# A decoder layer on one core: the first eight modulation chunks as column-grouped matmuls from 2 MB transfers

### What does this kernel compute?

```python
mod = jax.nn.silu(c) @ w_ada[l] + b_ada[l]          # (1, 2048) @ (2048, 9*2048)
sh1, sc1, g1, sh2, sc2, g2, sh3, sc3, g3 = jnp.split(mod, 9, axis=-1)
h = modulate(rms_norm(x, norm_ffn1[l]), sh1, sc1)   # x: 256 x 2048
x = x + 0.5 * g1[:, None, :] * swiglu(h, w1_gate[l], w1_up[l], w1_down[l])
...
# inside token mixing: 15 blocks of 32 tokens, two groups, flattened, through a small MLP
blocks = t[:, idx] + pe[None, None, :, None, :]
return jax.nn.silu(flat @ w1) @ w2                  # w1: (32*192 or 32*128) x 256
...
s = q @ k * scale + rel_bias[t5_bucket(dist)]       # bias depends on the distance alone
```

### What was edited?

The first eight chunks no longer use VectorE to accumulate. Each chunk is loaded as two halves of eight tiles (2 MB each) into a new ring of four, and all sixteen tiles are multiplied on TensorE by a stationary operand padded with zeros to 32 columns, tile k writing to the column group k mod 4, so that the sums of the groups lie in rows 0, 32, 64 and 96 of one bank. VectorE adds the bank to the bias row. The panels of the first unit are loaded in fours after four halves. The compression's four matmuls of a panel go to the four groups; its hidden layer is copied as 128 rows, and a matmul with a 0/1 matrix `pick` sums the groups while it turns them; SiLU comes after that. The bias rows come from nine matmuls that give 128 equal rows, which ScalarE copies and a plain store writes, now at the fourth unit of "gu0".

```diff
-START_STEPS = KD // 2 + 1
+START_STEPS = 9
+HALF = KD // 2
+HALVES = 2 * START_CHUNKS
...
+            def load_half(i):
+                q, a = i // 2, i // 2 % 2
+                col = ada_column(q) * CW
...
+                if i >= RING:
+                    sp.wait_ge(half_used, i - RING + 1)
+                k = i % 2 * HALF
+                sp.dma_start(ada_half[:, i % RING, :].rearrange("p (k n) -> p k n", k=HALF),
+                             w_ada_t[:, k:k + HALF, col:col + CW]).then_inc(half_landed[i % RING], 16)
+
+            for q in range(START_CHUNKS // 2):
+                for i in range(4 * q, 4 * q + 4):
+                    load_half(i)
+                for j in range(4 * q, 4 * q + 4):
+                    gate_up(0)(Unit("gu0", 0), j)
...
+            def start_half(i):
+                q = i // 2
...
+                pe.wait_ge(half_landed[i % RING], 16 * (i // RING + 1))
+                for kk in range(HALF):
+                    k, g = i % 2 * HALF + kk, kk % 4
+                    mm = pe.matmul(ps[32 * g:32 * g + 32, ROW_BANK[q % 2], :], silu_pad[:, k, :],
+                                   ada_half[:, i % RING, kk * CW:(kk + 1) * CW], start=k < 4, stop=k >= KD - 4)
+                mm.then_inc(half_used, 1)
...
+            start_half(0)
+            start_half(1)
+            pe.wait_ge(rel_rep_set, 1)
+            for h in range(HEADS + 1):
+                if h >= 4:
+                    pe.wait_ge(rev_done, h - 3)
+                pe.matmul(ps[:, h % 4, 0:384], rel_rep[:, h, :], bucket_sb[:, :], start=True, stop=True)\
+                    .then_inc(rev_mm, 1)
+            start_half(2)
+            turn_start(0)
+            start_half(3)
...
+            for i in range(START_CHUNKS // 2):
+                more = 4 * i + 4 < HALVES
+                turn_norm("ffn1", 2 * i, x_tile)
+                turn_start(2 * i + 1)
+                if more:
+                    start_half(4 * i + 4)
+                turn_norm("ffn1", 2 * i + 1, x_tile)
+                if more:
+                    start_half(4 * i + 5)
+                first_panel(4 * i)
+                first_panel(4 * i + 1)
+                if more:
+                    start_half(4 * i + 6)
+                    turn_start(2 * i + 2)
+                first_panel(4 * i + 2)
+                first_panel(4 * i + 3)
+                if more:
+                    start_half(4 * i + 7)
...
                 for l in range(4):
-                    mm = pe.matmul(ps[0:GROUPS * N_CMP, 6 + which // 2, 0:CMP_HID], blocks[:, l0 + l, :],
+                    mm = pe.matmul(ps[32 * l:32 * l + 32, 6 + which // 2, 0:CMP_HID], blocks[:, l0 + l, :],
                                    ada_raw[0:rows, m % RING, l * CMP_HID:(l + 1) * CMP_HID],
-                                   start=m in (0, 16) and l == 0, stop=m in (15, 23) and l == 3)
+                                   start=m in (0, 16), stop=m in (15, 23))
...
                 for i in range(4):
-                    mm = pe.transpose(ps[:, 4, i * 32:i * 32 + n], hid[:, i // 2, i % 2 * P:(i % 2 + 1) * P],
-                                      ident[0:n, 0:n])
+                    mm = pe.matmul(ps[:, 4, i * 32:(i + 1) * 32], hid[:, i // 2, i % 2 * P:(i % 2 + 1) * P],
+                                   pick[:, :], start=True, stop=True)
...
+            for h in range(HEADS + 1):
+                act.wait_ge(rev_mm, h + 1)
+                act.activation(rev_b[:, h, :], ps[:, h % 4, 0:384], ACT.Copy, scale=1.0 / SCALE).then_inc(rev_done, 1)
...
-                act.activation(hid[:, i, :], ps[0:GROUPS * N_CMP, 6 + i, 0:CMP_HID], ACT.Silu)\
+                act.activation(hid[:, i, :], ps[:, 6 + i, 0:CMP_HID], ACT.Copy)\
...
-            def start_chunk(q, after):
...
+            def add_start(q):
+                a = q % 2
+                dve.wait_ge(half_used, 2 * q + 2)
...
+                dve.tensor_tensor(acc[:, a, :], ps[:, ROW_BANK[a], :], b_row[:, a, :], ALU.add)\
+                   .then_inc(acc_step, START_STEPS)
...
+            add_start(0)
+            add_start(1)
+            sum_start(0)
             norm_x("ffn1")
...
+            for i in range(START_CHUNKS // 2):
+                sum_start(2 * i + 1)
+                first_features(i)
+                first_lo(4 * i)
+                round_tmp("ffn1", 2 * i + 1)
+                first_lo(4 * i + 1, 4 * i + 2, 4 * i + 3)
+                if i + 1 < START_CHUNKS // 2:
+                    add_start(2 * i + 2)
+                    sum_start(2 * i + 2)
+                    add_start(2 * i + 3)
```

More of the change, by code:

```diff
@@ L217, in decoder_layer @@
     rope_c = nc.inline_tensor(rope_table(), name="rope_cos_sin").ap()
-    bias_scratch = nc.dram_tensor("bias_by_distance", (HEADS + 1, P, 384), F32, kind="Internal")
+    bias_scratch = nc.dram_tensor("bias_by_distance", (P, HEADS + 1, 384), F32, kind="Internal")
     def tiles(w):
@@ L295, in decoder_layer @@
             v_rows = sb("v_rows", [NV, P], within=s)
+            rel_rep = sb("rel_rep", [BUCKETS + 1, HEADS + 1, P], within=s)
+            silu_pad = sb("silu_pad", [P, KD, 32], within=s)
+            ada_half = sb("ada_half", [P, RING, HALF * CW], within=s)
+            rev_b = sb("rev_b", [P, HEADS + 1, 384], within=s)
         with ExitStack() as s:
@@ L304, in decoder_layer @@
             with ExitStack() as s2:
-                kpe128 = sb("kpe128", [P, CMP_LEN, GROUPS * N_CMP], within=s2)
-                kpe64 = sb("kpe64", [ROPE, CMP_LEN, GROUPS * N_CMP], within=s2)
-                vpe = sb("vpe", [P, CMP_LEN, GROUPS * N_CMP], within=s2)
+                kpe128 = sb("kpe128", [P, CMP_LEN, 32], within=s2)
+                kpe64 = sb("kpe64", [ROPE, CMP_LEN, 32], within=s2)
+                vpe = sb("vpe", [P, CMP_LEN, 32], within=s2)
             kv_mla = sb("kv_mla", [P, TT, HEADS * 2 * P], within=s)
             with ExitStack() as s2:
-                hid = sb("hid", [GROUPS * N_CMP, 2, CMP_HID], within=s2)
+                hid = sb("hid", [P, 2, CMP_HID], within=s2)
+                pick = sb("pick", [P, 32], within=s2)
                 hidT = sb("hidT", [P, 4, GROUPS * N_CMP], within=s2)
@@ L323, in decoder_layer @@
         x_sq = sb("x_sq", [P, TT, D // CW])
-        rev_sb = sb("rev_sb", [HEADS + 1, 384])
         cmp_p = norm_tmp
@@ L341, in decoder_layer @@
         const_landed, x_landed, rel_landed = sem("const_landed"), sem("x_landed"), sem("rel_landed")
-        rel_set = sem("rel_set")
+        rel_set, rel_rep_set = sem("rel_set"), sem("rel_rep_set")
         ones_set, rows_set = sem("ones_set"), sem("rows_set")
@@ L348, in decoder_layer @@
                                           "actT_lo_done")} for f in range(2)]
-        nrm = {n: {m: sem(f"{m}_{n}") for m in ("squares", "mean", "root", "xn_done", "turned", "tmp_done",
-                                               "T_hi_done", "T_lo_done")}
-               for n in ("ffn1", "mix", "ffn2", "mla", "o", "final")}
+        to_rstd, to_T = ("squares", "mean", "root", "xn_done", "tmp_done"), ("turned", "T_hi_done", "T_lo_done")
+        nrm = {n: {m: sem(f"{m}_{n}") for m in to_rstd + to_T} for n in ("ffn1", "mix", "ffn2", "mla")}
+        nrm["o"] = {m: sem(f"{m}_o") for m in to_T}
+        nrm["final"] = {m: sem(f"{m}_final") for m in to_rstd[0:3]}
         gat = [{n: sem(f"{n}{f}") for n in ("diag_done", "gate_mm", "gate_b_done")} for f in range(3)]
@@ L362, in decoder_layer @@
                                  "cmp_turned", "cmp_copied", "cmp_pv", "cmp_o", "cmp_w_landed",
-                                 "rope_landed", "pads_set")}
+                                 "rope_landed", "pads_set", "cmp_pads_set", "pick_set")}
         final_done, final_b_landed, stored = sem("final_done"), sem("final_b_landed"), sem("stored")
@@ L378, in shift_col @@
             return mod_cols[:, c:c + 1]
-        ada_by_pe = sem("ada_by_pe")
+        half_used, silu_pad_set = sem("half_used"), sem("silu_pad_set")
+        half_landed = [sem(f"half_landed{s}") for s in range(RING)]
         def ada_use(q, p):
-            return 2 * q + p // RING + 1 + (CMP_PANELS // RING if q >= LATE else 0)
+            return 2 * (q - START_CHUNKS) + p // RING + 1 + (CMP_PANELS // RING if q >= LATE else 0)
         tile_done = sem("tile_done")
@@ L428, in load_ada @@
                     sp.dma_start(b_row[0:1, a, :], b_ada[0:1, bass.ds(col * CW, CW)]).then_inc(b_landed[a], 16)
[L430 to L438, removed]
+                if q0 == LATE and p < RING:
                     sp.wait_ge(A["cw_used"], CMP_PANELS - RING + p + 1)
@@ L461, in rows_of @@
                 return lambda U, j: load(U, j, columns(w, 2 * j, U, width), width)
[L464 to L474, removed]
+            def load_half(i):
+                q, a = i // 2, i // 2 % 2
+                col = ada_column(q) * CW
+                if i % 2 == 0:
+                    if ADA_BEFORE[q][1] is not None:
+                        sp.wait_ge(acc_step, ADA_BEFORE[q][2])
```

(106 more changed lines are left out.)

### What did one profiled run look like?

How to read it: one execution, slowest core, us unless ns; L and a number is a source line. 1 busy time by engine, 2 the same in 40 slices (tenths; PEclk the granted TensorE clock), 3 DMA queues, 4 the chain that set the end, 5 groups by cost and what they waited for, 6 DMA issues and landing times.

```text
span 2211.7 us, 28429 instructions
## 1 busy us (share of the span) xinstructions
PE 2118.4 (96%) x9352; PEld 1644.7 (74%) x9352; DVE 1382.9 (63%) x1839; ACT 918.6 (42%) x1142; POOL 43.4 (2%) x58
## 2 busy tenths in 40 slices
PE   5889999999998999899999989899999999999997
PEld 1348888888876777788866877788888888877776
DVE  4557777667775888767643766557774454444444
ACT  2234444444432334444433454444444444434332
POOL 0010000000000000000001300000000000000000
PEclk9999999999999999999999999999999999999999
DMA  8877787787887899588768413467886566646553
GB/s 315 300 259 270 267 288 264 260 286 259 291 276 205 314 340 324 192 285 282 259 205 271 134 39 133 143 207 262 290 270 186 177 185 184 184 162 216 184 186 127
DMA packets 272860, 513.19 MB, mean 232 GB/s; under 512 B 15954, under 2 KB 31485, under 8 KB 272417
## 3 DMA queue, kind: packets, MB, share of 16 engines
q1 hardware_dynamic: 270888, 508.37, 68.7%
q10 hardware_dynamic: 1913, 4.06, 0.9%
HBM read 508.50 MB, written 3.87 MB: 232 GB/s over the span
## 4 chain that ended last, share of the span: by engine, by line
PE 90%; DMA 4%; DVE 3%; issue 1%; ACT 1%; SPq 1%; ACTq 0%; POOL 0%; DVEq 0%
PE ps L604 27%; PE ps L606 27%; PE ps L605 27%; PE ps L642 2%; PE ps L845 2%; DMA ada_raw<-in_w_ada_dram 2%; DMA raw<-in_w_down_dram 1%; PE ps L686 1%; DVE ada_acc L1406 1%; DMA ada_raw<-in_w_cmp_k_dram 1%; PE ps L633 1%; PE ps L660 1%; DVE w_lo L1387 0%; PE ps L712 0%; PE ps L966 0%
## 5 line engine op out<-in xcount | busy, mean ns | idle before, releaser
L1387 DVE TENSOR_TENSOR w_lo<-raw,w_hi 128x1024 fp32r<-128x1024 f32 (+1 forms) x657 | 791.1, 1217 | 421.2 <-ACT w_hi L1094 417.8
L1094 ACT ACTIVATE w_hi<-raw 128x1024 fp32r<-128x1024 f32 (+1 forms) x657 | 686.5, 1054 | 824.3 <-PE ps L606 556.3
L604 PE MATMUL ps<-w_hi,hT_hi 128*128 128x512 f32 (+1 forms) x1856 | 741.3, 399 | 12.0 <-DVE w_lo L1387 3.5
L606 PE MATMUL ps<-w_hi,hT_lo 128*128 128x512 f32 (+1 forms) x1856 | 733.3, 395 | 0.0
L605 PE MATMUL ps<-w_lo,hT_hi 128*128 128x512 f32 (+1 forms) x1856 | 733.2, 395 | 0.0
L604 PEld LDWEIGHTS ps<-w_hi,hT_hi 128*128 128x128 f32 x1856 | 350.9, 189 | 104.5 <-issue 10.3
L606 PEld LDWEIGHTS ps<-w_hi,hT_lo 128*128 128x128 f32 x1856 | 350.7, 189 | 84.0
L605 PEld LDWEIGHTS ps<-w_lo,hT_hi 128*128 128x128 f32 x1856 | 351.0, 189 | 81.7 <-issue 1.0
L1406 DVE SCALAR_TENSOR_TENSOR ada_acc<-ada_raw,silu_c,ada_acc 128x512 f32<-128x512 f32 x476 | 357.7, 752 | 38.4 <-DMA ada_raw<-in_w_ada_dram 29.2
L604 PE MATMUL ps<-w_hi,actT_hi 128*128 128x512 f32 x704 | 286.2, 407 | 17.3 <-DVE w_lo L1387 14.0
L605 PE MATMUL ps<-w_lo,actT_hi 128*128 128x512 f32 x704 | 281.1, 399 | 0.0
(11 more groups left out here) (196 smaller groups left out, 1015.3 us busy)
## 6 DMA issues: line engine op xcount, KB each, us to landing
ada_raw<-in_w_ada_dram SPq DMA_DIRECT2D x288, 512.0 KB, 4.9
raw<-in_w_gate_dram SPq DMA_DIRECT2D x176, 512.0 KB, 4.0
raw<-in_w_up_dram SPq DMA_DIRECT2D x176, 512.0 KB, 4.7
raw<-in_w_down_dram SPq DMA_DIRECT2D x176, 512.0 KB, 4.6
raw<-in_w_in_dram SPq DMA_DIRECT2D x72, 512.0 KB, 4.8
raw<-in_w_out_dram SPq DMA_DIRECT2D x32, 512.0 KB, 4.4
raw<-in_w_uq_dram SPq DMA_DIRECT2D x9, 512.0 KB, 5.5
ada_raw<-in_w_cmp_k_dram SPq DMA_DIRECT2D x8, 512.0 KB, 6.9
```

The source lines that it names most:

```text
L604: pe.matmul(bank, lhs_hi, rhs_hi, start=start, stop=False)
L606: return pe.matmul(bank, lhs_lo, rhs_hi, start=False, stop=stop)
L1094: act.activation(part(U, w_hi, s), part(U, raw, s), ACT.Copy).then_inc(hi_done, 1)
L1387: dve.tensor_tensor(part(U, w_lo, s), part(U, raw, s), part(U, w_hi, s).bitcast(F32), ALU.subtract)\
```

### How fast was the old version?

| | before |
|---|---|
| median of three runs | 2214.94 us |
| profiled execution, its time | 2213.47 us |
| its span | 2211.7 us |
| busy TensorE / VectorE / ScalarE / GpSimd | 96% / 63% / 42% / 2% |
| mean granted TensorE clock | 0.985 |
| bytes moved | 513.19 MB, 232 GB/s over the span |

### Faster or slower?

Run time went down by 2.2%.

The changed kernel takes 2163.9 us (median of four runs, 2162.2 to 2168.56) against 2215.0 us: a ratio of 0.9778, 95% interval 0.9758 to 0.9797, or 51 us faster.

| first start of | before, us | after, us | gained so far, us |
|---|---|---|---|
| panel 12 of the first gate/up unit | 151.4 | 129.5 | 21.9 |
| the first down panel | 627.8 | 605.9 | 21.9 |
| the first matmul of the compression | 1138.8 | 1099.1 | 39.7 |
| the first panel behind the compression | 1187.5 | 1138.3 | 49.2 |
| end of the span | 2211.7 | 2162.6 | 49.1 |

A forecast was written before the change was run, and what follows sets the result against it. TensorE and transfers share the bound at the start, with transfers remaining after the change; the compression already waits for weights. Gains of 15 us in the start and 11 in the compression sum to 26: 2188 us, range 2175 to 2203.

The forecast's parts named there:

- What bounds the time where the change acts: Two places: first 151 us, bound shared by TensorE and transfers, and compression at 1139 to 1187 us; 26 us gained together.
- The column groups overlap four-fold: Start: four column groups overlap, factor of four; eight chunks are 256 records at about 0.11 us, 29 us against 58.
- groups that run one after another: Start: full 32-column groups do not overlap, 58 us more TensorE work, about 2260 us; strongest way to slower (slower 0.05).
- The start becomes a matter of transfers: Start: transfers remain, 115 us at 364 GB/s besides x; last half near 125 us, panel 12 near 136, gaining 15.
- The nine bias matmuls and their copies hide: Start: nine bias matmuls and ScalarE's copies sit before any panel and should hide behind transfers; no separate size given.
- The compression gains 11 us: Compression: some 10 MB at about 300 GB/s need 32 to 35 of 48.6 us; 11 of those 14 us counted.
- rounding work: Compression: the rest of the 14 us, beyond the 11 counted, goes into rounding work that comes due sooner.

### Why the prediction gave half of the gain

The prediction was 2188 us, from a sum of 26 us gained; the kernel takes 2163.9 us and gains 51. The direction was right, the size was not, and the main reason is a step that was missing.

- **What bounds the time where the change acts.** The prediction named two places, the start and the compression. That was the failed step: there is a third, the store of the bias rows, and the forecast priced neither its old form nor its new one. In the kernel before, the store was read from 9 partitions, each row repeated 128 times, and held up the loads of the down panels from 687 to 720 us; TensorE stood idle for 14.8 us between 692 and 732 us, and 17.8 us were lost. With that store added back to the changed kernel it took 2186.3 us, 22 us more. The same bytes at the same place from 128 partitions cost nothing that can be measured: 2166.6 us in one row of 13.8 KB, 2165.9 us in pieces of 1.5 KB. So the form of the store matters, not its place, its bytes or its number of pieces; whether the few partitions or the repeated reading of each row does it stays open. The Trainium skill, "DMA: Bandwidth & Descriptors" (Why a DMA increments its semaphore by 16 and not by 1), says that such a transfer runs on as many engines as the largest number up to 16 that divides the slowest dimension of both sides; by that I estimate 9 of 16 for the old form and 16 for the new. No run here shows the single engines; what the runs show is 180 ns of engine time for a piece of 1.5 KB in the old form against 64 from 128 partitions. The trace of the kernel before had it in sight: one slice of its profile page at 205 GB/s between neighbours at 276 and 314, in the middle of a steady weight stream, and under it a wait of ScalarE of 15.7 us for one down panel.

- **The column groups overlap four-fold.** Right at full clock. The forecast took 29 us of TensorE work, 0.11 us a record, from a line that already wrote four groups. A burst of sixteen records took 1.85 to 1.90 us at full clock, 0.12 us a record, but 3.3 to 3.6 us at a granted clock of 0.50 to 0.56, which the forecast did not count, and the matmuls were busy for 39.0 us in all. With a single group the busy time was 117.7 us and the kernel took 2230.2 us, 66 us more than the change; the forecast had put groups that run one after another at about 2260 us. The Trainium skill, "TensorEngine Tiling (Array Packing)" (Theoretical Speedup), gives up to four times for 32 columns; 117.7 against 39.0 us of busy time is three times, with part of the second at half the clock.

- **The start becomes a matter of transfers.** Right up to 104 us, and wrong for the last 26 us. Panel 12 of the first gate/up unit, the first of its last four, was forecast at 136 us, for 15 us of gain, and came at 129.5, for 21.9. One term that was mis-sized is the rate. The forecast divided 42 MB by 364 GB/s, taken between 20 and 40 us of the kernel before, where SyncE waited 9.8 us for TensorE and 3.7 us for VectorE to free slots; the changed kernel ran at 386 GB/s from 20 to 100 us, which makes 42 MB 6 us shorter (109 instead of 115). That this is nearly the difference of 6.5 us is in part luck, as the path behind it was another one. The forecast let the last 2 MB half of the modulation weights land at 125 us, behind all sixteen panels, and panel 12 follow 11 us later. In fact the last four panels are loaded behind it; it landed at about 114.6 us, TensorE was still busy with panels until 121.3, and panel 12 came 14.9 us after the landing. What makes the rate is shown in part: with a single column group it fell to 148 GB/s from 80 to 100 us, so it needs consumers that keep up; in pieces of 512 KB it was 386 GB/s as well, so it does not need large transfers. Whether it needs the room of 8 MB for outstanding loads no run shows.

- **The nine bias matmuls and their copies hide.** Right: the matmuls took 11.8 us on TensorE, at a granted clock of 0.52 between 20 and 40 us, while the transfers ran on at 387 GB/s, and behind them the chain still waited 16.9 us for a transfer, from 59.9 us.

- **The compression gains 11 us.** Close: it gained 9.5, and with a single group there the kernel took 2173.2 us, 9.3 us more. But the reason given for the rest was wrong: no rounding work stands in the chain of waits between 1095 and 1145 us, where transfers of these weights hold 65% and the compression's matmuls 18%. The stretch is 39.2 us long, not 32 to 35, and the assumed rate of about 300 GB/s was nearly met, 293 on average; but 11.5 MB were moved in it, not some 10, as other loads, a bias table of 1.2 MB among them, go between the weights. The rate was not even: between 1111 and 1127 us it was 200 and 243 GB/s, while TensorE, at a granted clock of 0.50, was busy for 6.4 and 7.6 of 8 us, and from 1095 to 1145 us the loads waited 23.7 us for it to free slots.

The measured 51 us thus have three causes, 49.2 us in the two profiled executions. The largest is 21.9 us from grouped matmuls that keep up with the transfers in the start, 17.8 us from a store that no longer blocks the weight stream, and 9.5 us from the grouped compression.

### What carries over to other kernels?

Price every part that a change touches, also the smallest: here a store of 1.77 MB in a run of 513 MB held a third of the gain, and was visible as a stretch in which TensorE waits while the transfers move few bytes. Here a low rate with waiting consumers pointed at the form of a transfer in flight, so look for what was issued just before. And when consumers are made faster, take the rate of the transfers from a stretch in which nothing holds the queue, or expect it to be higher than the one measured with them.

### What did the hardware show that was not expected?

- A store from 9 partitions, each row read 128 times, slowed not only itself. While it ran, issuing a load on the other queue took SyncE 3.3 to 3.7 us instead of 0.37, and loads of 512 KB landed in 15.9 us instead of 4.6.
- Pieces of 1.5 KB to memory are not slow in themselves: 64 ns of engine time each from 128 partitions, against 180 ns from 9 with each row read 128 times.
- In the grouped compression TensorE waited for transfers between short bursts, and its granted clock fell: 0.50 (the lower level, 1.2 GHz) between 1103 and 1127 us, with matmul records of 0.63 us, against 0.94 to 1.00 and 0.38 us with one group, where it was busy for 6.8 to 8.0 of every 8 us. The first eight matmuls of the panel behind still ran at 0.43 us instead of 0.24. Whether the lower clock also lengthened the compression itself, no run separates.
